# The head of a hybrid decoder step: table load, row statistics and constant products in another order

## The chip, the core and the metric

The kernel runs on one core of a Trainium2 chip. It uses five engines, which work at the same time and meet at semaphores: PE (TensorE: matrix products and transposes into PSUM), DVE (VectorE), ACT (ScalarE: functions from a table set that has to be loaded), POOL (GpSimd) and SP (SyncE, which here only issues transfers). The metric is device time in microseconds (us), the median of several runs.

## The reference

One inference step of one decoder layer, for 512 prompt rows and 64 sample rows (8 sequences of 8) that share the weights. Cut to what matters here:

```python
def hybrid_layer(x, pos0, ...):
    h = rmsnorm(x, norm1_g)              # x * rsqrt(mean(x*x) + eps) * g, row by row
    xa, ga, q, k, v, gate_a, gate_b = jnp.split(jnp.einsum('btd,de->bte', h, w_in), IN_SPLITS, axis=-1)
    # branch a: conv, RG-LRU; branch b: three groups of 4 heads of windowed attention on normed q, k
    ...
    merged = jax.nn.sigmoid(gate_a) * branch_a + jax.nn.sigmoid(gate_b) * branch_b
    x = x + jnp.einsum('btd,de->bte', merged, w_out)
    h2 = rmsnorm(x, norm2_g)
    # gf, vf: the halves of a causal conv over h2 @ w_up
    ...
    return x + jnp.einsum('btf,fd->btd', jax.nn.gelu(gf) * vf, w_down), states
```

D_MODEL is 1024, a head has 128 columns, all data are f32.

## The kernel before

All 576 rows stay on the chip from the first norm to the last product. Each f32 product is made of three products of a reduced f32 type: a value is split into a high part (ACT, a copy) and the low rest (DVE, a subtraction), and PE adds high·high, low·high and high·low. The work runs in stages: keys, queries and values with attention in between, then gates, LRU, two branch products, the output product, and the ConvFFN. This change lies in the first stage's head.

**Row tiles.** The 576 rows are five tiles, r = 0 to 4: four of 128 prompt rows and one of the 64 sample rows. Per head (hp) there are 15 row tiles (tl or s): keys, queries and values of five row tiles each. `row_tile` makes one: for each of eight blocks k of the 1024 inputs three products of 384 columns (line 588; the sample tile two per block), so 24 products.

**The head.** Before a row tile of the first five can run, its rows must be normed, transposed and split. This is a chain through the engines for each r:

- SP loads the rows into `x_tok` (x_in).
- ACT, `x_stat(r)`: Square with a row sum (line 925), then Sqrt of the mean (line 927).
- DVE, `x_scale(r)`: reciprocal (line 1279), then rows times reciprocal times gain row (line 1283). The gain row is made by PE, two products of one weight row each (line 756, row_ps), and read from PSUM.
- PE, `x_to_features(r)`: eight transposes into one of two PSUM banks (line 622, xT_ps). In the program of PE they stand inside row tile r − 1, ahead of block k = X_AT[r − 1].
- ACT, `x_hi(r)`: the high part, `h_hi` (line 933); DVE, `x_lo(r)`: the rest, `h_lo` (line 1291), which releases row tile r on PE (h_lo_rdy).

The weights of the first three units are loaded, and split, in halves of four blocks each (`hi_half`, line 920, and `lo_half`, line 1274): blocks 0 to 3, then 4 to 7; row tile 0 waits for the second half at k = 4. `gain_rows` (DVE, lines 1301 and 1302) takes two more constants out of PSUM, made by PE at lines 758 and 759.

Each engine runs its own list, in the order in which the code is written: nothing is reordered by a scheduler. SP issues, without waiting, tile 0's rows, constants, three first weight halves, tile 1's rows, three second halves, the rows of tiles 2, 3 and 4, and then the further weights, each behind a low part that frees its buffer.

PE's program starts so, and in ACT's and DVE's loops over s the steps of tile s + 1 stand so:

```python
            last.then_inc(row_ps, 1)
            mm(gbank(1), ones[0:1, :], gk_row[0:1, :], start=True, stop=True)
            tr(ps[0][:, 512 + GW:512 + GW + NG], nat_q[:, :], ident[0:NG, 0:NG]).then_inc(row_ps, 1)
            x_to_features(0)
```

```python
                    if hp == 0 and 1 <= s <= 3:
                        x_stat(s + 1)        # DVE: x_scale(s + 1)
                    ...
                    if hp == 0 and 1 <= s <= 3:
                        x_hi(s + 1)          # DVE: x_lo(s + 1)
```

Between the two stand the take of the row tile before out of PSUM and the split of a weight unit ahead.

Of the kernel before, what the change touches and what calls it, by code (L numbers as in the profile page):

```python
# [12 lines left out]
P = 128  # L13
# [101 lines left out]
X_AT = {0: 4, 1: 6, 2: 5, 3: 4}  # L115


def build(nc, t):
# [39 lines left out]
    with ctx:  # L158
# [150 lines left out]
        row_ps, row_taken = sem("row_ps"), sem("row_taken")  # L309
# [128 lines left out]
        def _(pool):  # L438
# [10 lines left out]
            pool.wait_ge(xT_ps, NTL)  # L449
# [109 lines left out]
        def _(pe):  # L559
            mm, tr = pe.matmul, pe.transpose  # L560

            def row_tile(hp, s, between={}, weights={}):
# [11 lines left out]
                if tl < NTL:  # L574
                    pe.wait_ge(h_lo_rdy, tl + 1)
# [6 lines left out]
                for k in range(KT):  # L582
                    for step in between.get(k, "").split():
                        attend(hp, step)
                    if k in weights:
                        pe.wait_ge(lo_ready, weights[k])
                    for n, (x, part) in enumerate(terms(k)):
                        last = mm(group(gbank(tl), HD), x, w_s[:, w0:w0 + 3, part, k, :], start=(k == 0 and n == 0),  # L588
                                  stop=(k == KT - 1 and n == len(terms(k)) - 1))
# [25 lines left out]
            def x_to_features(r):  # L615
                pe.wait_ge(x_norm, r + 1)
                if r >= 2:
                    pe.wait_ge(h_lo_rdy, r - 1)
                bank, n = (TRN, P) if r % 2 else (TQ, P)
                rows = NS if r == NCLS else P  # L620
                for c in range(KT):
                    last = tr(bank[:, c * rows:(c + 1) * rows], x_tok[0:rows, r, c * P:(c + 1) * P], ident[0:rows, 0:rows])  # L622
                last.then_inc(xT_ps, 1)

# [127 lines left out]

            pe.wait_ge(s_const, 16)
# [3 lines left out]
            last.then_inc(row_ps, 1)  # L757
            mm(gbank(1), ones[0:1, :], gk_row[0:1, :], start=True, stop=True)
            tr(ps[0][:, 512 + GW:512 + GW + NG], nat_q[:, :], ident[0:NG, 0:NG]).then_inc(row_ps, 1)
            x_to_features(0)  # L760
# [143 lines left out]
        def _(act):  # L904
# [24 lines left out]
            def x_hi(r):  # L929
                act.wait_ge(xT_ps, r + 1)  # L930
                bank = TRN if r % 2 else TQ
                if r < NCLS:
# [110 lines left out]
            act.dma_start(nat_q[:, :], t["q_norm_g"][0]).then_inc(s_rows, 16)  # L1043
            act.wait_ge(s_const, 16)
# [5 lines left out]
            for u in range(3):  # L1050
                hi_half(u, 1)
            x_hi(1)

            for hp in range(NH):
                for s in range(NSLOT):
                    tl = NSLOT * hp + s
                    prev = hp and s < 6
                    if hp == 0 and 1 <= s <= 3:
                        x_stat(s + 1)
# [21 lines left out]
                    if hp == 0 and 1 <= s <= 3:  # L1081
                        x_hi(s + 1)
# [178 lines left out]
        def _(dve):  # L1261
# [14 lines left out]
            def x_scale(r):  # L1276
# [4 lines left out]
                if r == 0:  # L1281
                    dve.wait_ge(row_ps, 1)
                STT(x_tok[0:rows, r, :], x_tok[0:rows, r, :], xst[0:rows, 2, r:r + 1], SC[0:rows, :],
                    ALU.mult, ALU.mult).then_inc(x_norm, 1)

            def x_lo(r):
                dve.wait_ge(h_hi_rdy, r + 1)
                bank = TRN if r % 2 else TQ
                if r < NCLS:
# [142 lines left out]

            dve.memset(nrm[:, 0, :], 1.0)
# [4 lines left out]
            gain_rows()  # L1438
            x_scale(1)
            for u in range(3):  # L1440
                lo_half(u, 1)
            x_lo(1)

            for hp in range(NH):
                for s in range(NSLOT):
                    B, r = divmod(s, NTL)
                    prev = hp and s < 6
                    if hp == 0 and 1 <= s <= 3:
                        x_scale(s + 1)
# [17 lines left out]
                    if hp == 0 and 1 <= s <= 3:  # L1467
                        x_lo(s + 1)
# [291 lines left out]
```

## Time and profile before

| | us |
|---|---|
| median of 3 runs (lowest, highest) | 1243.05 (1242.54, 1244.75) |
| the profiled execution, its own time | 1241.61 |
| its span in the trace | 1239.8 |
| PE busy | 1207.7 |
| DVE busy | 659.7 |
| ACT busy | 465.7 |
| POOL busy | 157.8 |

The span runs from the first to the last instruction of the trace; the execution's own time has 1.8 us more around it. An engine's busy time counts its instructions, not its waits. PE's weight loads have a row of their own (PEld) and overlap its products. The clock that a view shows for a stretch is that granted to PE, as a share of its full 2.4 GHz.

### The profile page before, as it was taken

Reading aid. Unit: us, or ns where it says so; the run is one execution under the profiler, and the core shown is the slowest. Engines: PE = TensorE matmul, PEld = TensorE weight load, DVE = VectorE, ACT = ScalarE, POOL = GpSimd, SP = SyncE. Lnnn points to the kernel's source line nnn. Section 1 sums busy time; section 2 is a strip of 40 time slices with the busy share of each in tenths; the row PEclk is TensorE's granted clock in tenths of the full one; section 3 lists DMA queues with packets and bytes.
Section 4 is the critical chain, followed back from the end, with each engine's and each line's share of the span. In section 5 each row is a group of like instructions: output and inputs, shape, how many; then the busy total and the mean of one; then the engine's idle time right before and its main releaser. Section 6 shows DMA issues by size and latency. Waiting matters only on the chain.

```text
span 1239.8 us, 21265 instructions
## 1 busy us (share of the span) xinstructions
PE 1207.7 (97%) x8831; PEld 1169.7 (94%) x8831; DVE 659.7 (53%) x1334; ACT 465.7 (38%) x712; POOL 157.8 (13%) x253
## 2 busy tenths in 40 slices
PE   6999999999999999999999999999999999999996
PEld 5898998999989999999999999999999999999996
DVE  4653543543432336565644557888438884388721
ACT  5433444434433345666633444222212222122221
POOL 1246125125122000000000000000100001000021
PEclk9999999999999999999999999999999999999998
DMA  8456336235222222222163222222322223222221
GB/s 235 110 167 173 77 107 168 78 102 159 77 83 75 64 73 83 71 69 78 34 187 90 68 69 86 79 78 81 90 85 76 79 83 90 84 73 81 85 85 48
DMA packets 178979, 117.14 MB, mean 94 GB/s; under 512 B 6931, under 2 KB 170919, under 8 KB 178887
## 3 DMA queue, kind: packets, MB, share of 16 engines
q1 hardware_dynamic: 167456, 87.34, 24.5%
q0 software_dynamic: 11440, 28.79, 8.3%
q8 instruction: 49, 0.80, 0.3%
q14 instruction: 24, 0.20, 0.1%
q10 hardware_dynamic: 10, 0.01, 0.0%
HBM read 107.66 MB, written 8.45 MB: 94 GB/s over the span
## 4 chain that ended last, share of the span: by engine, by line
PE 95%; DVE 2%; ACT 1%; issue 1%; DMA 0%; POOL 0%; ACTq 0%; POOLq 0%; DVEq 0%
PE ps L609 63%; PE ps L588 19%; PE ps L728 2%; PE ps L795 1%; PE ps L665 1%; PE ps L694 1%; PE ps L706 1%; PE ps L652 1%; PE ps L678 1%; PE ps L733 1%; PE ps L622 0%; PE ps L684 0%; PE ps L842 0%; PE ps L859 0%; DVE h L1291 0%
## 5 line engine op out<-in xcount | busy, mean ns | idle before, releaser
L609 PE MATMUL ps<-h,w_s 128*128 128x288 f32 x3840 | 519.7, 297 | 0.0
L609 PEld LDWEIGHTS ps<-h,w_s 128*128 128x128 f32 x3840 | 513.4, 189 | 1.2 <-issue 0.2
L915 ACT ACTIVATE w_s<-w_raw 128x1024 fp32r<-128x1024 f32 (+1 forms) x161 | 167.3, 1039 | 358.2 <-PE ps L609 358.2
L1268 DVE TENSOR_TENSOR w_s<-w_raw,w_s 128x1024 fp32r<-128x1024 f32 (+1 forms) x161 | 192.3, 1195 | 196.6 <-ACT w_s L915 196.6
L588 PE MATMUL ps<-w_s,h 128*128 128x384 f32 x1152 | 227.6, 346 | 5.0 <-DVE h L1291 5.0
L588 PEld LDWEIGHTS ps<-w_s,h 128*128 128x128 f32 x1152 | 198.4, 190 | 9.0 <-issue 4.1
L609 PE MATMUL ps<-g_hi,w_s 128*128 128x288 f32 x768 | 136.2, 297 | 1.6 <-DVE g_lo L1692 1.6
L609 PEld LDWEIGHTS ps<-g_hi,w_s 128*128 128x128 f32 x768 | 113.5, 189 | 1.9 <-ACT g_hi L1232 1.8
L609 PE MATMUL ps<-g_lo,w_s 128*128 128x288 f32 x384 | 82.2, 296 | 0.0
L543 POOL DMA_DIRECT2D out<-f_row x12 | 6.2, 516 | 510.3 <-ACT f_row L1239 510.3
L609 PEld LDWEIGHTS ps<-g_lo,w_s 128*128 128x128 f32 x384 | 61.8, 189 | 0.0
L1232 ACT ACTIVATE g_hi<-gm 128x576 fp32r<-128x576 f32 x24 | 16.4, 685 | 91.9 <-DVE gm L1681 91.9
L1341 DVE TENSOR_REDUCE nrm<-sq 128x3 f32<-128x384 f32 (+1 forms) x40 | 22.0, 549 | 51.6 <-ACT sq L964 46.1
L1408 DVE CUSTOM_DVE_ANT_0 prob<-ps,masks 128x512 f32<-128x512 f32 (+2 forms) x40 | 20.5, 549 | 49.1 <-PE ps L696 41.1
L609 PE MATMUL ps<-mg_hi,w_s 128*128 128x288 f32 x256 | 46.0, 296 | 0.0
L609 PE MATMUL ps<-y_hi,w_s 128*128 128x288 f32 x256 | 44.9, 296 | 0.0
L588 PE MATMUL ps<-w_s,hs 128*128 128x384 f32 x192 | 43.6, 360 | 0.4 <-DVE hs L1297 0.4
L609 PEld LDWEIGHTS ps<-mg_hi,w_s 128*128 128x128 f32 x256 | 38.1, 188 | 0.1
L609 PEld LDWEIGHTS ps<-y_hi,w_s 128*128 128x128 f32 x256 | 37.7, 189 | 0.3 <-issue 0.2
L588 PEld LDWEIGHTS ps<-w_s,hs 128*128 128x128 f32 x192 | 33.3, 196 | 1.5 <-issue 1.5
L964 ACT ACTIVATE sq<-ps 128x384 f32<-128x384 f32 x32 | 15.7, 490 | 49.5 <-PE ps L588 49.5
L1011 ACT ACTIVATE prob<-prob,stat 128x768 f32<-128x768 f32 (+1 forms) x20 | 18.5, 926 | 38.9 <-DVE stat L1413 38.9
(275 smaller groups left out, 1431.8 us busy)
## 6 DMA issues: line engine op xcount, KB each, us to landing
w_raw<-in_w_in SPq DMA_DIRECT2D x65, 512.0 KB, 3.9
w_raw<-in_w_up SPq DMA_DIRECT2D x48, 512.0 KB, 4.0
w_raw<-in_w_down SPq DMA_DIRECT2D x24, 512.0 KB, 3.9
kc<-in_cache_k_g POOLq DMA_DIRECT2D x48, 128.0 KB, 2.9
vc<-in_cache_v_g POOLq DMA_DIRECT2D x12, 512.0 KB, 6.3
w_raw<-in_w_br_a SPq DMA_DIRECT2D x8, 512.0 KB, 4.0
w_raw<-in_w_out SPq DMA_DIRECT2D x8, 512.0 KB, 3.9
x_tok<-in_x_prompt SPq DMA_DIRECT2D x4, 512.0 KB, 8.6
```

Source lines behind the costliest of these rows:

```text
L588: last = mm(group(gbank(tl), HD), x, w_s[:, w0:w0 + 3, part, k, :], start=(k == 0 and n == 0), stop=(k == KT - 1 and n == len(terms(k)) - 1))
L609: last = mm(pu[u % 2][:, 512 * a:512 * a + HALF], w[:, part, k, :], x[:, k, HALF * a:HALF * (a + 1)], start=(k == 0 and i == 0), stop=(k = ...
L652: tr(TQ[:, r * P:(r + 1) * P], buf[:, r, g, :], ident)
L665: last = tr(key_bank(b)[:, i * P:(i + 1) * P], kc[:, n % NKC, i, :], ident)
L728: last = mm(o_bank(), p_, v_, start=(n == 0), stop=(n == len(srcs) - 1), skip_group_check=(i == 0))
L915: A(w_s[:, ring(u), 0, 0:nkt[u], :], w_raw[:, u % NRAW, 0:nkt[u], :], ACT.Copy).then_inc(hi_ready, 1)
L964: A(sq[:, :], gbank(tl), ACT.Square).then_inc(sq_rdy, 1)
L1011: A(pr, pr, ACT.Exp, bias=stat[:, e % 4, 2:3], accum_out=stat[:, e % 4, 3:4]).then_inc(p_ready, 1)
L1232: A(g_hi[r % 2][:, i % PPR, :], gm[:, :], ACT.Copy).then_inc(g_hi_rdy, 1)
L1268: TT(w_s[:, ring(u), 1, 0:nkt[u], :], w_raw[:, u % NRAW, 0:nkt[u], :], w_s[:, ring(u), 0, 0:nkt[u], :], ALU.subtract).then_inc(lo_ready, 1)
L1341: dve.tensor_reduce(nrm[0:rows, 0, NG * r:NG * (r + 1)], group(sq[0:rows, :], HD), AX_X, ALU.add).then_inc(ss_done, 1)
L1408: last = dve.tensor_tensor_reduce(prob[:, s0:s0 + n], SC[:, s0:s0 + n], masks[:, m - C_PM:m - C_PM + n], SCALE, -3e38, ALU.add, ALU.max, s ...
```

## The change

Five edits, all in the head:

- **ACT** loads the table set with the square root by an instruction of its own, behind its three DMA issues and ahead of its first wait.
- **First row tile in two halves**: `x_scale(0)`, `x_to_features(0)`, `x_hi(0)` and `x_lo(0)` work on columns 0 to 511 and 512 to 1023 one after the other. Row tile 0 waits for the first half of `h_lo` at its start and for the second at k = 4.
- **Constant products**: `warm(n)` is new: n products of 128 by 384 ones, whose result nothing reads. Four stand ahead of the gain products (line 756 before), two behind them, one ahead of row tile 0. The products of lines 758 and 759 move behind `x_to_features(0)`, `gain_rows` behind the second weight halves. DVE fills `sq` with ones first of all.
- **Statistics two tiles ahead**: `x_stat(2)` stands ahead of `x_hi(1)`, `x_scale(2)` ahead of `x_lo(1)`; in the loop, s = 1 and 2 have `x_stat(s + 2)` and `x_scale(s + 2)`, and `x_hi(s + 1)` and `x_lo(s + 1)` come right behind, ahead of the take of the tile before and the weight split.
- **X_AT**: the transposes of row tiles 2, 3 and 4 stand ahead of block 2 of the tile before, not of blocks 6, 5 and 4.

The counts on xT_ps, x_norm, h_hi_rdy and h_lo_rdy rise by one for the extra half.

```diff
-X_AT = {0: 4, 1: 6, 2: 5, 3: 4}
+X_AT = {0: 4, 1: 2, 2: 2, 3: 2}
...
-            pool.wait_ge(xT_ps, NTL)
+            pool.wait_ge(xT_ps, NTL + 1)
...
                 if tl < NTL:
-                    pe.wait_ge(h_lo_rdy, tl + 1)
+                    pe.wait_ge(h_lo_rdy, tl + 2 if tl else 1)
...
                     if k in weights:
                         pe.wait_ge(lo_ready, weights[k])
+                        pe.wait_ge(h_lo_rdy, 1 + k // 4)
...
             def x_to_features(r):
-                pe.wait_ge(x_norm, r + 1)
                 if r >= 2:
-                    pe.wait_ge(h_lo_rdy, r - 1)
-                bank, n = (TRN, P) if r % 2 else (TQ, P)
+                    pe.wait_ge(h_lo_rdy, r)
+                bank = TRN if r % 2 else TQ
                 rows = NS if r == NCLS else P
                 for c in range(KT):
+                    if c == 0 or (r == 0 and c == KT // 2):
+                        pe.wait_ge(x_norm, r + 2 if r else 1 + 2 * c // KT)
                     last = tr(bank[:, c * rows:(c + 1) * rows], x_tok[0:rows, r, c * P:(c + 1) * P], ident[0:rows, 0:rows])
+                    if r == 0 and c == KT // 2 - 1:
+                        last.then_inc(xT_ps, 1)
                 last.then_inc(xT_ps, 1)
+
+            def warm(n):
+
+                for _ in range(n):
+                    mm(TRN[:, 512:512 + GW], sq[:, 0:P], sq[:, :], start=True, stop=True)
...
+            pe.wait_ge(warm_rdy, 1)
+            warm(4)
             pe.wait_ge(s_const, 16)
             pe.wait_ge(s_rows, 48)
...
             last.then_inc(row_ps, 1)
+            warm(2)
+            x_to_features(0)
             mm(gbank(1), ones[0:1, :], gk_row[0:1, :], start=True, stop=True)
             tr(ps[0][:, 512 + GW:512 + GW + NG], nat_q[:, :], ident[0:NG, 0:NG]).then_inc(row_ps, 1)
-            x_to_features(0)
+            warm(1)
...
             act.dma_start(nat_q[:, :], t["q_norm_g"][0]).then_inc(s_rows, 16)
+            act.preload_act_table_set("sqrt_and_others")
             act.wait_ge(s_const, 16)
             x_stat(0)
...
             for u in range(3):
                 hi_half(u, 1)
+            x_stat(2)
             x_hi(1)
...
+                    if hp == 0 and 1 <= s <= 2:
+                        x_stat(s + 2)
                     if hp == 0 and 1 <= s <= 3:
-                        x_stat(s + 1)
+                        x_hi(s + 1)
...
-                    if hp == 0 and 1 <= s <= 3:
-                        x_hi(s + 1)
...
-                STT(x_tok[0:rows, r, :], x_tok[0:rows, r, :], xst[0:rows, 2, r:r + 1], SC[0:rows, :],
-                    ALU.mult, ALU.mult).then_inc(x_norm, 1)
+                for c in (slice(0, D // 2), slice(D // 2, D)) if r == 0 else (slice(0, D),):
+                    STT(x_tok[0:rows, r, c], x_tok[0:rows, r, c], xst[0:rows, 2, r:r + 1], SC[0:rows, c],
+                        ALU.mult, ALU.mult).then_inc(x_norm, 1)
...
+            dve.memset(sq[:, :], 1.0).then_inc(warm_rdy, 1)
             dve.memset(nrm[:, 0, :], 1.0)
             x_scale(0)
             for u in range(3):
                 lo_half(u, 0)
             x_lo(0)
-            gain_rows()
             x_scale(1)
             for u in range(3):
                 lo_half(u, 1)
+            gain_rows()
+            x_scale(2)
             x_lo(1)
```

Three places in the engines' lists show what the diff moves.

PE from its start to row tile 0; the matmuls on `const` and `x_tok` are transposes, those on `w_s` and `h`, where they are shown, the row tile's. Before:

```order
L756 MATMUL ps<-g_row,const 128x512 [waits s_rows,s_const]
L756 MATMUL ps<-g_row,const 128x512
L758 MATMUL ps<-gk_row,const 128x384
L759 MATMUL ps<-const,nat_q 128x3
L622 MATMUL ps<-const,x_tok 128x128 [waits x_norm]
L622 MATMUL ps<-const,x_tok 128x128 x7
L588 MATMUL ps<-w_s,h 128x384 [waits lo_ready,h_lo_rdy]
L588 MATMUL ps<-w_s,h 128x384 x11
```

And of the change, whose next rows are row tile 0's:

```order
L632 MATMUL ps<-sq 128x384 [waits warm_rdy]
L632 MATMUL ps<-sq 128x384 x3
L767 MATMUL ps<-g_row,const 128x512 [waits s_rows,s_const]
L767 MATMUL ps<-g_row,const 128x512
L632 MATMUL ps<-sq 128x384 x2
L624 MATMUL ps<-const,x_tok 128x128 [waits x_norm]
L624 MATMUL ps<-const,x_tok 128x128 x3
L624 MATMUL ps<-const,x_tok 128x128 [waits x_norm]
L624 MATMUL ps<-const,x_tok 128x128 x3
L771 MATMUL ps<-gk_row,const 128x384
L772 MATMUL ps<-const,nat_q 128x3
L632 MATMUL ps<-sq 128x384
```

Four constant products stand ahead of the gain products, two behind them; the key row and the small transpose have moved behind the transposes, which have two waits now.

DVE from the first weight halves to the `h_lo` of row tile 1 and what follows. Before:

```order
L1274 TENSOR_TENSOR w_s<-w_raw,w_s 128x512 [waits hi_ready] x3
L1291 TENSOR_TENSOR h<-ps,h 128x8x128 [waits h_hi_rdy]
L1301 COPY gkb<-ps 128x384 [waits row_ps]
L1302 COPY gq<-ps 128x3
L1279 RECIPROCAL xst<-xst 128x1 [waits x_root]
L1283 SCALAR_TENSOR_TENSOR x_tok<-x_tok,xst,ps 128x1024 [waits x_rinv]
L1274 TENSOR_TENSOR w_s<-w_raw,w_s 128x512 [waits hi_ready] x3
L1291 TENSOR_TENSOR h<-ps,h 128x8x128 [waits h_hi_rdy]
L1279 RECIPROCAL xst<-xst 128x1 [waits x_root]
L1283 SCALAR_TENSOR_TENSOR x_tok<-x_tok,xst,ps 128x1024 [waits x_rinv]
L1341 TENSOR_REDUCE nrm<-sq 128x3 [waits sq_rdy]
L1268 TENSOR_TENSOR w_s<-w_raw,w_s 128x1024 [waits hi_ready]
```

And of the change:

```order
L1295 TENSOR_TENSOR w_s<-w_raw,w_s 128x512 [waits hi_ready] x3
L1316 TENSOR_TENSOR h<-ps,h 128x4x128 [waits h_hi_rdy] x2
L1300 RECIPROCAL xst<-xst 128x1 [waits x_root]
L1305 SCALAR_TENSOR_TENSOR x_tok<-x_tok,xst,ps 128x1024 [waits x_rinv]
L1295 TENSOR_TENSOR w_s<-w_raw,w_s 128x512 [waits hi_ready] x3
L1329 COPY gkb<-ps 128x384 [waits row_ps]
L1330 COPY gq<-ps 128x3
L1300 RECIPROCAL xst<-xst 128x1 [waits x_root]
L1305 SCALAR_TENSOR_TENSOR x_tok<-x_tok,xst,ps 128x1024 [waits x_rinv]
L1319 TENSOR_TENSOR h<-ps,h 128x8x128 [waits h_hi_rdy]
```

Between the second weight halves and the `h_lo` of row tile 1 (the last row here) stand the gain rows and the scaling of row tile 2, which came behind it before. ACT's list has the statistic of row tile 2 ahead of the high part of row tile 1 in the same way.

PE from the start of row tile 1 to the start of row tile 3. Before:

```order
L588 MATMUL ps<-w_s,h 128x384 [waits h_lo_rdy,row_taken]
L588 MATMUL ps<-w_s,h 128x384 x17
L622 MATMUL ps<-const,x_tok 128x128 [waits h_lo_rdy,x_norm]
L622 MATMUL ps<-const,x_tok 128x128 x7
L588 MATMUL ps<-w_s,h 128x384 x6
L588 MATMUL ps<-w_s,h 128x384 [waits h_lo_rdy,g_free]
L588 MATMUL ps<-w_s,h 128x384 x14
L622 MATMUL ps<-const,x_tok 128x128 [waits h_lo_rdy,x_norm]
L622 MATMUL ps<-const,x_tok 128x128 x7
```

And of the change:

```order
L589 MATMUL ps<-w_s,h 128x384 [waits h_lo_rdy,row_taken]
L589 MATMUL ps<-w_s,h 128x384 x5
L624 MATMUL ps<-const,x_tok 128x128 [waits x_norm,h_lo_rdy]
L624 MATMUL ps<-const,x_tok 128x128 x7
L589 MATMUL ps<-w_s,h 128x384 x18
L589 MATMUL ps<-w_s,h 128x384 [waits h_lo_rdy,g_free]
L589 MATMUL ps<-w_s,h 128x384 x5
L624 MATMUL ps<-const,x_tok 128x128 [waits x_norm,h_lo_rdy]
L624 MATMUL ps<-const,x_tok 128x128 x7
```

The eight transposes of the next tile stood behind 18 and 15 products of the tile before; they stand behind six.

## Rows read from the trace of the kernel before

**Rows 1.** The page: PE's busy time, and the last chain by engine.

```profile
PE 1207.7 (97%) x8831; PEld 1169.7 (94%) x8831; DVE 659.7 (53%) x1334; ACT 465.7 (38%) x712; POOL 157.8 (13%) x253
...
PE 95%; DVE 2%; ACT 1%; issue 1%; DMA 0%; POOL 0%; ACTq 0%; POOLq 0%; DVEq 0%
```

**Rows 2.** The chain in time, 0 to 50 us: start, length, what.

```profile
5.55 3.76 PE ps L756 x4
...
9.42 1.29 DVE x_tok L1283
...
10.75 1.98 PE ps L622 x8
...
15.09 4.21 PE ps L588 x12
...
23.43 3.36 PE ps L588 x18
26.79 0.89 PE ps L622 x8
```

**Rows 3.** The timeline: start, length, engine, line; in brackets idle before it, and releaser.

```profile
30.13 2.88 PE L588 MATMUL ps<-w_s,h 128*128 128x384 f32 x15 [1.42 <-DVE h L1291]
...
36.35 2.35 PE L588 MATMUL ps<-w_s,h 128*128 128x384 f32 x12 [0.88 <-DVE h L1291]
...
42.05 3.02 PE L588 MATMUL ps<-w_s,hs 128*128 128x384 f32 x16 [0.41 <-DVE hs L1297]
```

**Rows 4.** The timeline of the first 12 us, DVE, ACT and PE.

```profile
0.82 0.07 DVE L1433 MEMSET nrm<- 128x15 f32 x1 [0.82 <-PEq L1751]
...
4.84 1.28 ACT L925 ACT_TABLE_LOAD   x1 [4.84 <-DMA x_tok<-in_x_prompt]
...
7.31 1.28 ACT L927 ACT_TABLE_LOAD   x1
...
9.09 1.48 PE L758 MATMUL ps<-gk_row,const 1*128 1x384 f32 x2
...
10.62 1.88 DVE L1274 TENSOR_TENSOR w_s<-w_raw,w_s 128x512 fp32r<-128x512 f32 x3
```

**Rows 5.** The timeline from 21 to 25 us, ACT and DVE.

```profile
21.00 1.03 ACT L933 ACTIVATE h<-ps 128x1024 fp32r<-128x1024 f32 x1 [4.30 <-PE ps L622]
21.92 1.05 ACT L925 ACTIVATE x_sq<-x_tok 128x1024 f32<-128x1024 f32 x1
22.06 1.23 DVE L1291 TENSOR_TENSOR h<-ps,h 128x1024 fp32r<-128x1024 f32 x1 [3.30 <-ACT h L933]
...
23.62 1.28 DVE L1283 SCALAR_TENSOR_TENSOR x_tok<-x_tok,xst,ps 128x1024 f32<-128x1024 f32 x1
```

**Rows 6.** Windows of line 588: stretch, length, PE, PEld, clock, DMA share, GB/s.

```profile
15.09:19.09 4.00, 4.00 (x12) 3.70 (x12) 1.00 0.35 79
20.66:23.20 2.54, 2.41 (x12) 2.09 (x12) 1.00 1.16 289
```

**Rows 7.** The timeline of SP's issues, two single issues.

```profile
5.43 0.74 SPq L419 DMA_DIRECT2D w_raw<-in_w_in  x1
...
6.21 2.59 SPq L429 DMA_DIRECT2D x_tok<-in_x_prompt  x1
```

**Rows 8.** DMA issues in those two windows: count, KB, us from issue to landing.

```profile
w_raw<-in_w_in SPq DMA_DIRECT2D x1, 256.0 KB, 8.9
...
x_tok<-in_x_prompt SPq DMA_DIRECT2D x1, 512.0 KB, 10.6
```

**Rows 9.** PE's timeline around 66 us and around 620 us.

```profile
65.82 3.33 PE L637 MATMUL ps<-const,nat_f 20*128 20x20 f32 x48
...
619.99 0.53 PE L609 MATMUL ps<-att_hi,w_s 128*128 128x288 f32 x2 [2.33 <-DVE sg_b L1588]
```

**Rows 10.** Windows of PE: stretch, length, PE busy, clock, DMA share, GB/s.

```profile
69.00:72.00 3.00, 3.00 (x11) 0.50 0.30 55
...
622.00:625.00 3.00, 3.00 (x14) 0.51 0.84 276
```

More of the change, by code:

```diff
@@ L308, in build @@
             "x_sqd", "x_root", "x_rinv", "x_norm", "xT_ps", "h_hi_rdy", "h_lo_rdy"))
-        row_ps, row_taken = sem("row_ps"), sem("row_taken")
+        row_ps, row_taken, warm_rdy = sem("row_ps"), sem("row_taken"), sem("warm_rdy")
         vt_ps, vt_ready, tab_link, ln_fix = sem("vt_ps"), sem("vt_ready"), sem("tab_link"), sem("ln_fix")
@@ L929, in x_hi @@
             def x_hi(r):
-                act.wait_ge(xT_ps, r + 1)
                 bank = TRN if r % 2 else TQ
-                if r < NCLS:
+                if r:
+                    act.wait_ge(xT_ps, r + 2)
+                if r == 0:
+                    for q in range(2):
+                        k = slice(4 * q, 4 * q + 4)
+                        act.wait_ge(xT_ps, q + 1)
+                        A(h_hi[:, k, CLS[0]:CLS[0] + P], group(bank[:, 512 * q:512 * q + 512], P), ACT.Copy).then_inc(h_hi_rdy, 1)
+                elif r < NCLS:
                     A(h_hi[:, :, CLS[r]:CLS[r] + P], group(bank[:, :], P), ACT.Copy).then_inc(h_hi_rdy, 1)
@@ L1282, in x_scale @@
                     dve.wait_ge(row_ps, 1)
-                STT(x_tok[0:rows, r, :], x_tok[0:rows, r, :], xst[0:rows, 2, r:r + 1], SC[0:rows, :],
-                    ALU.mult, ALU.mult).then_inc(x_norm, 1)
+                for c in (slice(0, D // 2), slice(D // 2, D)) if r == 0 else (slice(0, D),):
+                    STT(x_tok[0:rows, r, c], x_tok[0:rows, r, c], xst[0:rows, 2, r:r + 1], SC[0:rows, c],
+                        ALU.mult, ALU.mult).then_inc(x_norm, 1)
             def x_lo(r):
-                dve.wait_ge(h_hi_rdy, r + 1)
                 bank = TRN if r % 2 else TQ
-                if r < NCLS:
+                if r:
+                    dve.wait_ge(h_hi_rdy, r + 2)
+                if r == 0:
+                    for q in range(2):
+                        dve.wait_ge(h_hi_rdy, q + 1)
+                        k, c = slice(4 * q, 4 * q + 4), slice(CLS[0], CLS[0] + P)
+                        TT(h_lo[:, k, c], group(bank[:, 512 * q:512 * q + 512], P), h_hi[:, k, c], ALU.subtract).then_inc(h_lo_rdy, 1)
+                elif r < NCLS:
                     c = slice(CLS[r], CLS[r] + P)
@@ L1447, in _ @@
                     prev = hp and s < 6
+                    if hp == 0 and 1 <= s <= 2:
+                        x_scale(s + 2)
                     if hp == 0 and 1 <= s <= 3:
-                        x_scale(s + 1)
+                        x_lo(s + 1)
                     if s == 0 and hp:
@@ L1466, in _ @@
                     split_ahead(hp, s)
-                    if hp == 0 and 1 <= s <= 3:
-                        x_lo(s + 1)
                     if prev and s:
```

## The prediction

> All times are microseconds from the start of the span; "tile" is a row tile of the key, query and value stage, counted from 0.
>
> **What bounds the kernel now.** I read the page first: PE is busy 97% of the span, and the chain of work that ended last lies on PE for 95% of it [rows 1]. An edit counts only where it lets PE do its list earlier. So I took the chain in order of time over the first 45 us, where the diff is. Tile 0 starts at 15.09, behind the gain products (5.55), the scaling of the first rows (9.42), eight transposes (10.75) and the split. Tile 1 starts at 23.43 [rows 2]. PE's timeline then shows three waits for the h_lo part of the next tile: 1.42, 0.88 and 0.41 before tiles 2, 3 and 4 [rows 3]. Behind tile 4 the order is the same in both kernels and every load is released by PE's own progress, so what tile 4 gains the end gains. Of the 18.62 from tile 1 to tile 4 (42.05 − 23.43), 2.71 is the three waits; PE's own work per tile is 5.28, 5.34 and 5.29 (the differences of the starts less the waits).
>
> **Removed: two table loads, 1.28 each** [rows 4]. The first waited for the first rows (4.84), the second sat between Square and Sqrt. One load now runs at the head, behind three DMA issues, where ACT has nothing to do until 4.84. Square also needs the constants; they were there for PE's first product at 5.55, so it starts by then, and from Square to the scaling takes 1.70 in a tile without table loads (21.92 to 23.62 [rows 5]). The first scaling could run at 7.3 instead of 9.42. But it needs the gain row (row_ps) too, and before, the gain products ended at 9.31 [rows 2], last by a hair. So the loads alone are worth 0.1; the rest hangs on when PE makes the gain row.
>
> **Added: seven filler products, four of them ahead of the gain row.** The trace of before has no such product. The nearest row is the two f32 gain products, 512 columns wide, 3.75 [rows 2]; four of 384 columns are 1.5 times as much, 5.6. They wait for a memset on DVE, whose first one began at 0.82 [rows 4]; I let them start at 1.3 (estimate), so at half clock they end at 6.9, the gain products at 10.6. At full clock both are half as long.
>
> Which clock? The clock column reads 1.00 from the start, but the durations tell more: twelve products of 384 columns take 4.00 from 15.09 and 2.41 from 20.66 [rows 6]. So PE ran at 1.2 GHz until about 20 and at 2.4 GHz after. The five us of one-row products from 5.55 did not raise it; the dense products from 15.09 did, after some five us. The fillers are dense like the latter and last as long, so I take full clock from about 6 on: gain row at about 8, scaled halves at 8.7 and 9.3 (1.28 in two [rows 5]). Two more fillers hold PE until 9.3, transposes end at 10.3. On DVE the three first weight halves follow, 1.88 [rows 4], to 11.2 (before, ACT had them ready when DVE came, at 10.62), then h_lo of the first half, half of 1.23 [rows 5]: tile 0 starts at about 12.0, 3.1 earlier. The halving costs ACT and DVE one short instruction more each, while PE waits for the weight halves anyhow.
>
> **Moved: statistics two tiles ahead.** In the new order ACT does the statistic of tile 2 ahead of h_hi of tile 1, and DVE scales tile 2 ahead of h_lo of tile 1. Tile 2's rows are issued at 6.21 and land 10.6 later, at 16.8 [rows 7, 8]; SP's list is unchanged, so this stays. From Square to scaled takes 2.98 (21.92 to 24.90), h_lo 1.23 [rows 5], and PE started 0.14 behind h_lo's end (22.06 + 1.23, and 23.43). So tile 1 starts at 16.8 + 2.98 + 1.23 + 0.14 = **21.2**, 2.2 earlier than 23.43. Could something else be later? h_hi of tile 1 runs behind the statistic, from 18.3 to 19.3 (1.03 [rows 5]), under the scaling. The second weight halves land by 5.43 + 8.9 = 14.3 [rows 7, 8]; ACT and DVE are through the last at 16.3 (estimate), the gain rows copied behind them are done at 17. Tile 0's second half needs these: it ends at 16.3 + 2.4 = 18.7, and PE then waits 2.5 for tile 1. With tile 2 behind tile 1 again, tile 1 could start near 19.1; the new order gives 2 us away to a landing.
>
> Behind that, the transposes of tile r + 1 stand after six products of tile r, not after 12 to 18, and its rows are scaled already. For tile 2: six products (1.2, by 12 in 2.41 [rows 6]) and transposes (0.89 [rows 2]) end at 23.3, h_hi at 24.3, h_lo at 25.6; PE comes to tile 2 at 21.2 + 5.28 = 26.5. The wait of 1.42 is gone with 0.9 to spare. ACT has the take of tile 0, a weight split and the next statistic in between, some 3.5 (estimate by their widths, against 1.05 for 1024 [rows 5]), so until 27.8; tile 3's transposes end at 28.6, so its h_hi is not held. Its h_lo ends at 30.9, PE comes at 26.5 + 5.34 = 31.8; for tile 4 it is the same with some 0.8 to spare. If that spare were used up, up to 2.71 would come back.
>
> **Sum.** 2.2 + 2.7 = **4.9**: tile 4 starts at 37.1. The profiled execution took 1241.6 (span 1239.8, 1.8 around it), so 1236.7; the median of the runs shown is 1.4 above that execution, so I forecast 1243.05 − 4.9 = **1238.1**. The gain rows' later copy, the raised POOL wait and the extra semaphore steps lie under this.
>
> **Rivals.**
> 1. *The clock falls in PE's wait before tile 1.* Before, a wait of 2.33 ahead of 619.99 was followed by half clock (0.51 over the three us from 622 [rows 9, 10]), which loses 1.5 of work; the wait of 1.42 was not [rows 3]. The new wait of 2.5 is like the former. Against it: if PE does tile 0 at half clock, that wait shrinks to nothing. Gain 3.4: 1239.7.
> 2. *The clock falls before tile 0.* For it: 48 small transposes from 65.82, and half clock from 69 to 72 [rows 9, 10], though PE was never idle; the new head has one-row products and transposes between its fillers. Tile 0 then takes 4.0 + 2.0 + 4.0 (twelve products [rows 6], eight transposes at 10.75 [rows 2], twelve products) from 12.0, and tile 1 starts at 22.0: gain 4.1, 1238.9. The Trainium skill ("TensorE: Matmul & The Clock Gate", Part 4, PE-mode transpose) says that transposes do not count as PE activity for the clock; the trace agrees at 65.82 to 72. By that rule the fall before tile 0 is likely, and the time 1238.9.
> 3. *The fillers don't raise the clock; they only stand in the queue.* Gain row at 10.6, two fillers (2.8) to 13.4, transposes (2.0) to 15.4, key row (1.48 [rows 4]), small transpose (0.4, estimate) and a filler (1.4) to 18.7, twelve products to 22.7, transposes to 24.7, h_hi, h_lo and 0.14: tile 1 at 27.1, or 28.7 if the second twelve run at half clock too. That is 3.7 to 5.3 later than 23.43; less 2.71, it is 1.0 to 2.6 slower than before: **1244.8**. It decides from a start of tile 1 at 26.1 on (23.43 + 2.71). For it: the products from 5.55 raised nothing. Against: those fill one row of 128, the fillers all.
> 4. *The third row tile lands earlier* than before's 16.8: tile 1 at down to 19.1, gain up to 7.0, 1236.1. Nothing in SP's list speaks for it.
>
> **How the numbers follow.** Forecast 0.50, rival 1 0.20, rival 2 0.11, rival 3 0.14, rival 4 0.05. A measurement of this kernel tells some 0.2%, 2.5 us, from no change. The forecast, rivals 2 and 4 are faster by more; rival 1 is with about 0.7; rival 3 is mostly within it, and at its worst slower. So faster 0.77, same 0.18, slower 0.05. The range runs from rival 4 to 1.5, one more half-clock stretch, above rival 1: 1236.1 to 1241.2; rival 3 is what it leaves out.
>
> **What the new profile would show.** One table load before 4, Square at about 5.5; fillers from 1.3 and gain products in about 1.9, not 3.75; tile 0 at 12.0; tile 1 at 21.2, released by DVE's h_lo, with the statistic of tile 2 released by its landing at 16.8; no wait over 0.2 before tiles 2, 3, 4; tile 4 at 37.1. I am wrong if the gain products still take 3.7 and tile 0 starts after 15, if tiles 2 to 4 still wait for h_lo, or if something behind tile 4 gives the gain back.

## The result, and the profile after

The changed kernel takes 1233.62 us (median of nine executions, 1231.24 to 1235.10); the kernel before, run beside it, 1241.87 (nine, 1235.08 to 1244.75). The ratio on record is 0.9945, with a 95% interval from 0.9924 to 0.9967: faster by 6.8 us, between 4.1 and 9.4 (the two medians by themselves lie 8.25 apart). The forecast was 1238.1 in a range of 1236.1 to 1241.2, so the sign was right and the time lies 2.5 us below the range.

The profiled execution after took 1231.62 (span 1229.8). Its page shows the same bound as [rows 1], PE and a last chain that lies on PE:

```profile
PE 1205.9 (98%) x8845; PEld 1166.3 (95%) x8845; DVE 660.2 (54%) x1337; ACT 464.8 (38%) x712; POOL 157.9 (13%) x253
...
PE 95%; DVE 2%; ACT 1%; POOL 1%; DMA 0%; issue 0%; ACTq 0%; POOLq 0%; DVEq 0%
```

PE's timeline of the first 45 us, after (start, length, engine, line, what, count; in brackets the idle time before, and what ended it):

```profile
1.33 5.04 PE L632 MATMUL ps<-sq 128*128 128x384 f32 x8 [1.33 <-DVE sq L1461]
6.30 1.98 PE L767 MATMUL ps<-g_row,const 1*128 1x512 f32 x4
...
12.36 2.35 PE L589 MATMUL ps<-w_s,h 128*128 128x384 f32 x12
...
16.06 2.38 PE L589 MATMUL ps<-w_s,h 128*128 128x384 f32 x12 [0.48 <-DVE w_s L1295]
19.30 1.28 PE L589 MATMUL ps<-w_s,h 128*128 128x384 f32 x6 [0.86 <-DVE h L1319]
...
21.21 4.43 PE L589 MATMUL ps<-w_s,h 128*128 128x384 f32 x24
25.48 1.03 PE L624 MATMUL ps<-const,x_tok 128*128 128x128 f32 x8
...
34.59 2.93 PE L589 MATMUL ps<-w_s,hs 128*128 128x384 f32 x16
37.36 5.36 PE L589 MATMUL ps<-w_s,h 128*128 128x384 f32 x30
```

Read it from the top. Four fillers fill PE from 1.33 (the trace records each as two), and the gain products take 1.98 where they took 3.76 [rows 2]. Tile 0's first twelve products take 2.35 instead of 4.21 and start 2.73 earlier, at 12.36. Tile 1 starts at 19.30 (before 23.43), tile 4 (the row with hs) at 34.59 (before 42.05), and the three waits of [rows 3] are gone: nothing stands in brackets behind 19.30. The last row, thirty products behind tile 4, is what the expectations below call tile 5; it started at 44.91 before and starts at 37.36 now.

ACT's and DVE's timeline in the same stretch:

```profile
1.84 1.28 ACT L1063 ACT_TABLE_LOAD   x1 [1.84 <-issue]
5.29 1.06 ACT L938 ACTIVATE x_sq<-x_tok 128x1024 f32<-128x1024 f32 x1 [2.17 <-DMA const<-in_consts]
...
15.03 1.06 ACT L938 ACTIVATE x_sq<-x_tok 128x1024 f32<-128x1024 f32 x1 [0.78 <-DMA x_tok<-in_x_prompt]
```

```profile
8.40 1.41 DVE L1305 SCALAR_TENSOR_TENSOR x_tok<-x_tok,xst,ps 128x512 f32<-128x512 f32 x2 [1.43 <-PE ps L767]
...
16.54 0.16 DVE L1300 RECIPROCAL xst<-xst 128x1 f32<-128x1 f32 x1
16.74 1.28 DVE L1305 SCALAR_TENSOR_TENSOR x_tok<-x_tok,xst,ps 128x1024 f32<-128x1024 f32 x1
17.94 1.22 DVE L1319 TENSOR_TENSOR h<-ps,h 128x1024 fp32r<-128x1024 f32 x1
```

The one table load runs at 1.84, with nothing waiting for it. The scaling (8.40) waits 1.43 for the gain products, as the prediction had it. The square of tile 2's rows at 15.03 waits for their landing, and it is the landing that is new: 15.0 us, where the trace before had 16.8 [rows 7, 8]. What stands behind it is the chain of the prediction, square to scaled (16.74 + 1.28 = 18.02), h_lo (17.94, 1.22), tile 1 at 19.30. At 16.54 DVE was through with its own list too (weight halves, gain rows), so here landing and list arrive together, and this trace alone doesn't tell which of them sets tile 1.

The profiled pair differs by 10.0 us, more than the medians, and only 7.55 of that is the head. Two rows of the last chain, before and then after, say where most of the rest is from (start, length, products):

```profile
619.99 20.95 PE ps L609 x144
...
759.76 117.58 PE ps L609 x882
```

```profile
614.42 19.45 PE ps L610 x144
...
752.67 114.66 PE ps L610 x882
```

At the first row the lead is down to 619.99 − 614.42 = 5.57: in between, after has a stretch at half clock behind the 48 small transposes that is twice as long as before's [rows 10], as a window of PE shows (granted clock 0.53 over six us):

```profile
60.00:66.00 6.00, 6.00 (x36) 0.53 0.37 91
```

Then the 144 products take 20.95 before and 19.45 after, because only before fell to half clock there [rows 10], and the 882 products take 117.58 and 114.66. So 7.55 − 1.98 + 1.50 + 0.02 + 2.92 = 10.0. Only the first term belongs to the change: the three larger ones behind it (the half-clock stretch, the 144 and the 882 products) change from one execution of one kernel to the next, as the runs below show.

### The profile page after: what moved, and what is told of

The parts are those of the page before. It is cut to its first block, busy times and chain, and to the rows that moved or that the text cites. A ratio compares the mean times of both kernels' runs of the same rounds, so it can differ in the third digit from the quotient of the medians.

```text
span 1229.8 us, 21297 instructions
## 1 busy us (share of the span) xinstructions
PE 1205.9 (98%) x8845; PEld 1166.3 (95%) x8845; DVE 660.2 (54%) x1337; ACT 464.8 (38%) x712; POOL 157.9 (13%) x253
## 4 chain that ended last, share of the span: by engine, by line
PE 95%; DVE 2%; ACT 1%; POOL 1%; DMA 0%; issue 0%; ACTq 0%; POOLq 0%; DVEq 0%
PE ps L610 63%; PE ps L589 19%; PE ps L737 2%; PE ps L808 1%; PE ps L703 1%; PE ps L674 1%; PE ps L715 1%; PE ps L661 1%; PE ps L742 1%; PE ps L687 1%; DMA kc<-in_cache_k_g 0%; PE ps L693 0%; PE ps L855 0%; PE ps L872 0%; PE ps L632 0%
```

## The experiments

All times of the head are from one profiled execution each; medians and ratios are against the kernel before, run on the same chip. "Tile 1" is the start of its first product, "behind 4" that of the thirty products behind tile 4.

| kernel | tile 0 | tile 1 | behind 4 | median us | ratio (interval) |
|---|---|---|---|---|---|
| before (first trace) | 15.09 | 23.43 | 44.91 | 1241.87 | |
| after (first trace) | 12.36 | 19.30 | 37.36 | 1233.62 | 0.9945 (0.9924 to 0.9967) |
| e1 before again | 15.21 | 23.12 | 44.61 | 1241.79 | 1.0020 (0.9999 to 1.0041) |
| e2 after again | 13.09 | 19.95 | 38.00 | 1234.83 | 0.9956 (0.9937 to 0.9976) |
| e3 no fillers | 13.69 | 22.03 | 40.11 | 1236.47 | 0.9966 (0.9946 to 0.9986) |
| e4 old order of statistics | 12.88 | 18.8 | 40.27 | 1235.47 | 0.9965 (0.9947 to 0.9983) |
| e5 tile 2's statistics behind tile 1 | 12.72 | 18.6 | 36.98 | 1233.18 | 0.9944 (0.9920 to 0.9967) |
| e6 fillers of one row | 17.68 | 24.68 | 42.73 | 1238.87 | 0.9979 (0.9959 to 1.0000) |
| e7 new order alone | 14.95 | 22.95 | 41.00 | 1239.02 | 0.9972 (0.9947 to 0.9998) |
| e8 no table load at the head | 13.02 | 19.87 | 37.93 | 1233.85 | 0.9949 (0.9929 to 0.9969) |
| e9 tile 2's rows later | 11.83 | 22.67 | 43.44 | 1236.91 | 0.9973 (0.9951 to 0.9994) |
| e10 the same on e5 | 12.04 | 17.9 | 37.86 | 1233.99 | 0.9955 (0.9933 to 0.9978) |
| e11 four fillers only | 12.74 | 20.13 | 38.18 | 1232.91 | 0.9956 (0.9938 to 0.9973) |
| e12 first tile in one piece | 12.89 | 19.46 | 37.51 | 1232.64 | 0.9939 (0.9914 to 0.9963) |

Where tile 1 follows tile 0 without a wait (e4, e5, e10), its products stand in one row with the last twelve of tile 0; its start is that row's plus 2.13, half of the 4.27 from 21.21 to 25.48 for 24 products. The intervals are about 0.4% wide, 5 us, so the medians tell heads apart only where they differ by several us; the smaller steps are read from the traces.

**The two kernels again.** No edit.

> The kernel before once more, unchanged. Theory A, the head alone makes the difference: tile 5 starts at 44.9 within 0.3 again, whatever the whole execution takes, and the time differs from the kernel before by nothing but the spread of single executions (1235 to 1245). The landing of tile 2's rows (16.8 in the first trace of before, 15.0 in the change's) differs between executions of the same kernel by up to 2 us. Theory B, the change itself made those rows land sooner: they land at 16.8 within 0.3 here. For the first loop of the ConvFFN (882 products in 117.6 before, 114.7 in the change): theory A says its pace is drawn anew in each execution, either value may come; theory B says it is tied to the changed head, 117.6 here.

> The change once more, unchanged. Theory A: tile 5 starts at 37.4 within 0.5, tile 1 at 19.3 if tile 2's rows land at 15.0 and up to 21.2 if they land at 16.8; the first loop of the ConvFFN takes 117.6 or 114.7, as it falls. Theory B (the change ties both): rows at 15.0, tile 1 at 19.3, loop at 114.7 once more.

Before again lies at 44.61, after again at 38.00. With two later traces of before (e13, e14: 44.18 and 43.80) before has a mean of 44.38 and after of 37.68, a head 6.7 earlier, beside the 6.8 of the ratio. From tile 1 to the products behind tile 4 before takes 21.48 and 21.49, after 18.06 and 18.05.

In e2 the rows of tile 2 landed at 14.9, and still tile 1 came at 19.95 and not at 19.3, as theory A had it. ACT's and DVE's rows of e2 show why:

```profile
14.93 1.06 ACT L938 ACTIVATE x_sq<-x_tok 128x1024 f32<-128x1024 f32 x1
...
17.20 0.15 DVE L1300 RECIPROCAL xst<-xst 128x1 f32<-128x1 f32 x1
```

The square is as early as in the first trace, but DVE came to tile 2's reciprocal only at 17.20, since its list, without a pause from the first scaling on, began behind gain products that ended at 9.01 (8.28 in the first trace). From that reciprocal to tile 1 it is 2.75 (2.76 in the first trace). So DVE's list alone set tile 1 here.

**The fillers.** e3 takes all seven out; their products are read by nothing.

```diff
-            warm(4)
 ...
-            warm(2)
 ...
-            warm(1)
```

> The change without its seven filler products (all else, and so the result, the same). Theory A, the fillers raise the clock ahead of the gain products: without them the gain products start at 5.5 and take 3.75 again, tile 0 starts at 13.5 to 14 and does its first twelve products in 4.0 instead of 2.35, tile 1 starts at about 22 and tile 5 at 40 instead of 37.4: some 2.8 us slower than the change. Rival, the fillers only stand in PE's queue and the clock rises by itself: the gain products end sooner, at 7.4 to 9.3, tile 0 starts at 12.4 or before, and tile 5 at 37.4 or before.

PE's timeline of e3:

```profile
5.54 3.75 PE L766 MATMUL ps<-g_row,const 1*128 1x512 f32 x4 [5.54 <-DMA nat_q<-in_q_norm_g]
...
13.69 4.21 PE L589 MATMUL ps<-w_s,h 128*128 128x384 f32 x12
```

The gain products are back at 3.75, the first twelve of tile 0 at 4.21, and the end of the head is 2.1 to 2.8 later than in the change. e6 keeps seven fillers in their places but lets each use one row of 128:

```diff
-                    mm(TRN[:, 512:512 + GW], sq[:, 0:P], sq[:, :], start=True, stop=True)
+                    mm(TRN[:, 512:512 + GW], sq[0:1, 0:P], sq[0:1, :], start=True, stop=True)
```

> The change with fillers that use one row of weights and one of data instead of 128, same number, same columns, same place (nothing reads them). Theory A, only products on many rows raise the clock: the clock stays low until tile 0, the gain products take 3.7 behind the fillers and end at 10.2 to 10.6, tile 1 starts at 26 to 28.7 and tile 5 at 43.5 to 46, so no faster than before or up to 2 us slower. Rival, any busy PE raises it: like the change, tile 5 at 37.4 to 38.

```profile
1.33 5.48 PE L632 MATMUL ps<-sq 1*128 1x384 f32 x8 [1.33 <-DVE sq L1461]
6.61 3.62 PE L767 MATMUL ps<-g_row,const 1*128 1x512 f32 x4
...
12.72 1.97 PE L624 MATMUL ps<-const,x_tok 128*128 128x128 f32 x8
...
17.68 3.65 PE L589 MATMUL ps<-w_s,h 128*128 128x384 f32 x12
21.17 1.03 PE L624 MATMUL ps<-const,x_tok 128*128 128x128 f32 x8
21.96 2.34 PE L589 MATMUL ps<-w_s,h 128*128 128x384 f32 x12
```

PE is never idle from 1.33 on, and still the gain products take 3.62, the transposes at 12.72 take 1.97 and tile 0's first twelve 3.65. Only behind these does it run at full speed (1.03 and 2.34). The rise to full speed came behind tile 0's own products, which fill all rows, as it did in before. This is rival 3 made real. That it isn't slower than before (1238.87 and 1240.72) is because tile 0's second half ran at full speed already: tile 1 came at 24.68, ahead of the 26.1 from which that rival decides. e11 keeps the first four fillers and drops the three behind them:

```diff
 warm(4)
 ...
-            warm(2)
 ...
-            warm(1)
```

> The changed kernel with only the first four filler products; the two behind the gain products and the one behind the key row's are gone (nothing reads them). Theory A (the later three keep TensorE from idling long enough to lose its clock): the clock rises as before, at 5 to 8 us, falls again between about 8 and 13 us, tile 0's twelve products take 3 to 4 us instead of 2.35, and tile 5 starts up to 1 us later than in the change. Rival (the four alone are enough, the pauses are too short to matter): nothing changes, tile 5 at 37.0 to 38.0.

PE's timeline and a window of e11 (stretch, length, PE busy, granted clock, DMA share, GB/s):

```profile
6.51 1.98 PE L767 MATMUL ps<-g_row,const 1*128 1x512 f32 x4
9.41 1.82 PE L624 MATMUL ps<-const,x_tok 128*128 128x128 f32 x8 [0.93 <-DVE x_tok L1303]
...
12.74 4.05 PE L589 MATMUL ps<-w_s,h 128*128 128x384 f32 x12
```

```profile
10.00:13.00 3.00, 3.00 (x10) 0.50 1.16 318
```

The clock fell again, to 0.50 from 10 on, and tile 0 took 4.05 instead of 2.35: the later three fillers are what keeps it up over the one-row products, the pause of 0.93 and the transposes. At tile 1 it cost 0.2 to 0.8 (20.13; 19.95 and 19.30 in the change), and as much at the end of the head (38.18), since in the change PE waits there for DVE and the slower tile 0 uses that wait up. With 0.38 of wait left before tile 1 (0.86 after), most of the cover is gone.

**The order of the statistics.** e4 is the change with the old order, e7 the kernel before with the new order alone.

```diff
-X_AT = {0: 4, 1: 2, 2: 2, 3: 2}
+X_AT = {0: 4, 1: 6, 2: 5, 3: 4}
 ...
-            x_stat(2)
             x_hi(1)
 ...
-                    if hp == 0 and 1 <= s <= 2:
-                        x_stat(s + 2)
                     if hp == 0 and 1 <= s <= 3:
-                        x_hi(s + 1)
+                        x_stat(s + 1)
 ...
+                    if hp == 0 and 1 <= s <= 3:
+                        x_hi(s + 1)
```

(and the same on DVE with x_scale and x_lo; e7 has these lines the other way round).

> The change with statistics, scaling and X_AT as before (one tile ahead, transposes ahead of blocks 4, 6, 5, 4); table, halves and fillers as in the change. Theory A: tile 1 starts when tile 0 ends, about 18.4, 0.9 sooner than in the change, since it no longer waits for tile 2's rows; but the waits before tiles 2, 3 and 4 are back with 1.3, 0.9 and 0.4, so tile 5 starts at about 39, 1.6 later than in the change. Rival, the earlier head alone is what counts and the waits come and go with the clock: tile 5 at 37.4 or before, no wait over 0.5 before tiles 2 to 4.

> The kernel before with the statistics two tiles ahead and the transposes ahead of block 2, and nothing else of the change. Theory A: tile 0 at 15.1 and tile 1 at 23.1 to 23.4 as before (its own chain is later than the landing), the three waits gone, and with each wait about 0.25 of restart on top of the idle time: tile 5 at 41.2 to 41.6, 3.4 sooner than before. Rival, the restart is not real and a wait costs its idle time alone: tile 5 at 42.0 to 42.3, 2.7 sooner. Landing of tile 2's rows: 15 if tied to this order, else either.

```profile
16.68 5.48 PE L589 MATMUL ps<-w_s,h 128*128 128x384 f32 x30 [0.60 <-DVE w_s L1294]
...
25.50 2.88 PE L589 MATMUL ps<-w_s,h 128*128 128x384 f32 x15 [1.42 <-DVE h L1318]
...
31.71 2.34 PE L589 MATMUL ps<-w_s,h 128*128 128x384 f32 x12 [0.88 <-DVE h L1318]
...
37.41 3.01 PE L589 MATMUL ps<-w_s,hs 128*128 128x384 f32 x16 [0.41 <-DVE hs L1324]
```

```profile
22.95 1.28 PE L588 MATMUL ps<-w_s,h 128*128 128x384 f32 x6 [0.37 <-DVE h L1292]
...
24.86 4.42 PE L588 MATMUL ps<-w_s,h 128*128 128x384 f32 x24
...
29.91 4.47 PE L588 MATMUL ps<-w_s,h 128*128 128x384 f32 x24
```

In e4 tile 1 follows tile 0 directly (30 products in one row), and the waits of 1.42, 0.88 and 0.41 are back to the hundredth. In e7 they are gone and nothing else is. From the mean of before (44.38) the order alone wins 3.4 to the end of the head, the rest alone 4.1 (e4), both together 6.7: some 0.8 is lost where they meet (1.0 if the later traces of the same two kernels, e16 with 40.29 and e15 with 40.52, are taken in), because the new order puts tile 2's square and scaling ahead of tile 1's own lines. e5 takes that back:

```diff
-            x_stat(2)
             x_hi(1)
+            x_stat(2)
 ...
-            x_scale(2)
             x_lo(1)
+            x_scale(2)
```

> The change with one swap on ACT and on DVE: the statistic and scaling of tile 2 behind the high and low part of tile 1 again (transposes still ahead of block 2, the rest as in the change). Theory A, tile 1 waits in the change only for the landing of tile 2's rows and the steps behind it: tile 1 starts right behind tile 0's last product (wait under 0.3), 0.8 to 1 sooner than in the change, wherever the rows land, and tile 5 0.8 sooner. Rival, the transposes ahead of block 2 then wait for the scaling instead: the wait moves to behind tile 1's first six products and tile 5 starts no sooner. On the landing of tile 2's rows, seen at 16.9 to 17.5 in three traces with the old order and at 15.0 to 15.4 in three with the new one: if it is tied to the order of the statistics it is 15 here or 17 by what this swap does to it; if it is chance, either.

```profile
16.42 3.42 PE L589 MATMUL ps<-w_s,h 128*128 128x384 f32 x18 [0.48 <-DVE w_s L1295]
20.02 1.06 PE L624 MATMUL ps<-const,x_tok 128*128 128x128 f32 x8 [0.18 <-DVE x_tok L1305]
```

Tile 1's products follow without a wait, and the 0.18 before tile 2's transposes is all that is left. Its head is the best of the traces, 0.4 and 1.0 ahead of the change's two; its median, 1233.18, can't be told from that of the change.

**The landing.** e9 lets SP issue tile 3's rows ahead of tile 2's, in the change; e10 does the same in e5.

```diff
-            for r in range(2, NCLS):
+            for r in (3, 2):
```

> The changed kernel, with one thing moved: SyncE issues the rows of the fourth row tile ahead of those of the third, so that the third tile's rows land later; nothing else differs. Theory A (tile 1's start hangs on that landing, because the third tile's square, scaling and the lines behind them stand ahead of tile 1's own last lines on VectorE): the third tile's rows land at about 17.5 to 18.2 us instead of 15.0, tile 1 starts at about 22.0 to 22.5 us (19.3 and 19.95 in the two traces of the change) and tile 5 at about 40.0 to 40.4 (37.4 and 38.0). Rival (VectorE's own list of work sets tile 1, the landing is only near it): tile 5 within 0.6 of the change, at 37.4 to 38.0.

> The same swap of the two row loads, on the version with the third tile's statistics behind tile 1's own lines (e5). Theory A: tile 1 starts directly behind tile 0's transposes, at about 18.6 to 18.9 us, whatever the landing; the later landing comes out at the products behind it, whose wait grows from 0.18 to about 1, and tile 5 starts at about 38.0, 1 us behind e5 (36.98) and 2 ahead of the run with the swap alone. Rival (the order on VectorE is of no weight): tile 5 at about 40, as in the run with the swap alone.

ACT's and PE's timeline of e9, and a window of PE:

```profile
18.41 1.06 ACT L938 ACTIVATE x_sq<-x_tok 128x1024 f32<-128x1024 f32 x1 [3.31 <-DMA x_tok<-in_x_prompt]
```

```profile
16.21 2.38 PE L589 MATMUL ps<-w_s,h 128*128 128x384 f32 x12 [0.71 <-DVE w_s L1295]
22.67 2.26 PE L589 MATMUL ps<-w_s,h 128*128 128x384 f32 x6 [4.08 <-DVE h L1319]
```

```profile
22.00:25.00 3.00, 2.33 (x8) 0.50 0.95 316
25.00:28.00 3.00, 3.00 (x13) 0.50 0.10 40
```

The square of tile 2's rows starts at 18.41, 3.38 later than after, and tile 1 at 22.67, 3.37 later: theory A to the hundredth for a landing this late, with DVE done with its list at 16.69 and waiting for it. For a landing at 15 or before, e2 above shows the rival's case, DVE's list; tile 1 goes by the later of the two. What neither theory had is the end, 43.44 instead of 40.0 to 40.4. The clock fell in PE's wait of 4.08 (0.50 over 22 to 28): rival 1, which the change itself, with its wait of 0.86, does not meet.

PE's timeline of e10:

```profile
15.75 3.42 PE L589 MATMUL ps<-w_s,h 128*128 128x384 f32 x18 [0.52 <-DVE w_s L1295]
20.87 1.06 PE L624 MATMUL ps<-const,x_tok 128*128 128x128 f32 x8 [1.70 <-DVE x_tok L1305]
```

With tile 2 behind tile 1, tile 1 follows tile 0 whatever the landing, and the late rows come out as a wait of 1.70 before tile 2's transposes (1 was expected). The end of the head, 37.86, is 5.6 earlier than in e9.

**The table load and the halves.** e8 leaves out the load at the head (the load then runs ahead of the first square), e12 centres the first tile in one piece (its semaphore steps go back to one per tile).

```diff
-            act.preload_act_table_set("sqrt_and_others")
```

```diff
-                for c in (slice(0, D // 2), slice(D // 2, D)) if r == 0 else (slice(0, D),):
+                for c in (slice(0, D),):
```

> The change without the table load at the head (two loads of 1.28 stand behind the landing of the first rows again). Theory A, the gain row sets the first scaling: Square at 6.1 and the reciprocal done at 9.1, so the first scaling starts at 9.1 instead of 8.4 to 9.0; tile 0 up to 0.7 later, tile 1 within 0.3, since it waits for tile 2's rows and the second weight halves: tile 5 within 0.4 of the change. Rival, the loads are on the path: tile 5 some 1.3 to 2.6 later.

> The changed kernel with the first tile's centring in one piece instead of two halves. Theory A (tile 0's start isn't what sets tile 1): tile 0 starts about 0.85 us later, at 13.2 to 13.9, and tile 1 and tile 5 stay within 0.4 us of the change (tile 5 at 37.4 to 38.4). Rival (the halves carry through): tile 1 and tile 5 0.8 us or more later than in the change.

e8 starts tile 0 at 13.02 and the products behind tile 4 at 37.93, between the two traces of the change (37.36 and 38.00); e12 starts tile 0 at 12.89 and them at 37.51. So one trace each shows no loss at the end of the head. It doesn't show that there is none, since PE was through with the gain products earlier in both (at 7.65 and 7.97) than in the change's traces (8.28 and 9.01). PE's and DVE's timeline of e8:

```profile
5.70 1.95 PE L767 MATMUL ps<-g_row,const 1*128 1x512 f32 x4
...
8.86 0.16 DVE L1299 RECIPROCAL xst<-xst 128x1 f32<-128x1 f32 x1 [7.56 <-ACT xst L940]
```

DVE began its list 1.2 behind the end of the gain products, released by ACT's root and so behind ACT's two loads: the table load was on the path to tile 1 there (reciprocal of tile 2 at 17.12, tile 1 at 19.87). In e12 DVE's list from the first scaling to that reciprocal takes 8.62 (8.09 to 16.71), in the change 8.14 and 8.07: the halves save some 0.5 of it. What either edit is worth at the end of the head stays open.

**Is the landing the order's doing?** Four more executions: before twice, e4's kernel, e7's kernel.

> The kernel before, once more, for the landing of the third row tile alone (16.9 and 17.3 us in its two traces so far; 14.5 to 15.2 in most traces with the new order of the statistics). Theory C (chance of an execution: nothing that runs ahead of the landing differs between the orders): some of the executions with the old order land it at 14.5 to 15.3. Rival (the order brings it): with the old order always at 16.7 or later.

> The kernel before, a second look for the same landing. Theory C: at about 15 or about 17, either. Rival: at 16.7 or later.

> The change with the old order of the statistics, once more for the landing of the third row tile (17.2 in its trace so far). Theory C: at about 15 or about 17, either. Rival: at 16.7 or later.

> The kernel before with the new order alone, once more for the landing of the third row tile (14.7 in its trace so far). Theory C: at about 15 or about 17, either. Rival: at 14.5 to 15.3.

They took 1242.18, 1237.72, 1233.44 and 1231.45 us. In e14, the kernel before, SP issues tile 2's rows at 6.46, and they land 7.8 later, at 14.3 (the DMA view of that issue, KB and us to landing):

```profile
6.46 1.48 SPq L429 DMA_DIRECT2D x_tok<-in_x_prompt  x2
```

```profile
x_tok<-in_x_prompt SPq DMA_DIRECT2D x1, 512.0 KB, 7.8
```

e15, with the old order as well, has them at 14.9, e13 at 16.0, e16 at 15.1. So the order does not fix it: both orders have early and late landings. Over the sixteen traces with SP's list unchanged the landing lies at or below 15.4 in eleven and at 16.0 to 17.2 in five. The late ones are four of the six with the old order and one of the ten others; that the order makes a late landing likelier is not excluded by so few, and nothing in the lists shows how it would. In the late ones one of the load's 16 parts comes 1.0 to 2.5 us behind the other 15, which are all in by 15.7.

## Why the prediction was wrong, point by point

The mechanisms held but for what sets tile 1. The fillers raised the clock (from about 6, as forecast) and halved the gain products (1.98, forecast 1.9; 1.95 to 2.36 in the ten traces with fillers of 128 rows); the square waits for the constants (5.29, forecast 5.5); tile 0 came at 12.36 (13.09 in e2, forecast 12.0); the three waits are gone. Nothing behind tile 4 took the gain back: from the products there to the 144 near 620 it is 573.70 in e14, the kernel before, and 573.72 to 573.96 in the five traces of other kernels that have no half-clock stretch behind the small transposes either (e6, e9, e11, e12, e16). Three sizes were off, all in the same direction.

- **"Tile 2's rows are issued at 6.21 and land 10.6 later, at 16.8 … so this stays."** This is the step that failed. The formula behind it is good where the landing comes last: landing + 2.98 + 1.23 + 0.14 = landing + 4.35 gives 19.4 for the landing at 15.03 (measured 19.30) and 22.76 for that at 18.41 in e9 (measured 22.67). Its input was one execution's, and with a landing at 15 DVE's own list is as late or later: for e2 the formula gives 19.25, and 19.95 was measured, 2.75 behind the reciprocal at 17.20. The term of 2.2 measured 4.13 in the profiled pair (23.43 − 19.30), 3.5 against e2, and 3.3 by the means of the four traces of before (22.90) and the two of the change (19.63). The prediction had this as rival 4, with a chance of 0.05, because "nothing in SP's list speaks for it"; but SP's list does not fix the landing, and before's own executions span 14.3 to 17.2. Its floor of 19.1 for tile 1 left DVE's list out: with the gain rows copied at 17, as the prediction had it, the 2.75 gives 19.75 under any landing.
- **"Three waits 2.71."** From tile 1 to tile 4 the time fell from 18.62 to 15.29, by 3.33. Each wait costs 0.2 more than its idle row shows: without a wait a group starts ahead of the recorded end of the one before (21.21 + 4.43 = 25.64, and the next row starts at 25.48), and with one that overlap is lost as well.
- **The base of 1243.05.** The median of three lay above that of the nine beside the change, 1241.87, and of later, larger sets (1239.03 to 1240.72). 1241.87 less the 7.46 by which tile 4 came earlier in the pair is 1234.4, 0.8 from what was measured.

The chance of faster, 0.77, is also not what its parts give: 0.66 for the forecast and rivals 2 and 4, and 0.7 of rival 1's 0.20, make 0.80.

Of the rivals, the fall of the clock in the wait before tile 1 did not come, since the wait was 0.86 and not 2.5; e9 shows that it does come with 4.08. The fall before tile 0 did not come either. The rule of the Trainium skill named there ("TensorE: Matmul & The Clock Gate", Part 4, PE-mode transpose: a transpose doesn't count as PE being busy in the same way) is not contradicted: in e11, where only one-row products, a pause and transposes lay between the fillers and tile 0, the clock was at 0.50 by 10 us. The change has two fillers and then one in that stretch, and the clock did not fall. The 48 transposes that the prediction called as witness were followed by half clock in twelve of the 18 traces and not in six, so how the clock counts a transpose, no run here shows by itself. Rival 3 fell with the second row of the new timeline (1.98); e6 shows that it would have held for fillers of one row.

What stays open is what makes one execution's landing later than another's, what the table load and the halves are worth at the end of the head, and e5's gain of up to 1 us there, which the medians can't confirm.

## What to carry to other kernels

A landing read from one profile is one draw: before it enters a sum as a bound, look whether the work can be ordered so that nothing early hangs on it (e5 and e10 keep tile 1 free of a landing that moved from 15.1 to 17.7). Then ask what comes second: here DVE's own list stood right behind the landing. Filler products ahead of the real work paid here where they used all 128 rows (one-row fillers did not). Those in the later gaps kept tile 0 at full clock, but the end of the head moved by no more than 0.2 to 0.8 with them, about what the change's two traces differ by. When waits are removed, count their idle rows and some 0.2 us for each restart, and take the base from as many executions as the differences that you forecast need.

## What the runs showed of the hardware that was not expected

- In e6 one-row products and transposes kept PE busy without a gap shown from 1.33 to 17.68, and it was still at half speed (1.97 for eight transposes at 12.72, 1.03 at 21.17).
- The loop of 882 products ran at 0.1333 us each (117.58) in fifteen traces and at 0.1300 (114.66) in three: after, e15 and e16. e7 and e16 are the same kernel, 1239.11 and 1231.45 us in their profiled executions, and 2.93 of that lies in this loop.
- The same wait of 2.33 ahead of the 144 products near 620 us was followed by half clock in five executions (20.95 to 20.98 for the 144 in before, e3, e5 and e6, 20.56 in e12) and not in the other thirteen (19.44 to 19.46). Likewise a stretch at half clock behind the 48 small transposes is absent in six (e6, e9, e11, e12, e14, e16), short in eight, before among them, and about twice as long in after, e1, e7 and e13.
- Before alone spans 1235.1 to 1244.8 us in its nine executions. The loop (2.9) and the half-clock stretches (1.5 for one) are the parts of such differences that the traces show; what sets them in an execution stays open.
